# A hybrid mLSTM/HGRN2 encoder step: four weight units copied once to bfloat16 in DRAM and loaded from that copy

### What does this kernel compute?

```python
def _layer(x, ...):
    h = _rmsnorm(x, g_mix)
    proj = h @ w_in                                      # (B,T,N_IN)
    qk_pre, v_m, o_m, if_pre, f_h, i_h, q_h, g_h, gate_a, gate_b = jnp.split(proj, pts, axis=-1)
    ...                                                  # conv, chunkwise mLSTM -> hm
    hm = _rmsnorm(hm, g_mnorm).reshape(B, T, D_M) * jax.nn.sigmoid(o_m.astype(f32))
    y_a = hm.astype(x.dtype) @ w_branch_a
    ...                                                  # chunkwise HGRN2 -> oh
    oh = _rmsnorm(oh.reshape(B, T, D_H), g_hnorm) * jax.nn.silu(g_h.astype(f32))
    y_b = oh.astype(x.dtype) @ w_branch_b
    u = jax.nn.sigmoid(gate_a) * y_a + jax.nn.sigmoid(gate_b) * y_b
    x = x + u @ w_out
    h2 = _rmsnorm(x, g_ffn)
    x = x + jnp.square(jax.nn.relu(h2 @ w_ff1)) @ w_ff2
```

### What was edited?

The four output gate units (numbers 12 to 15) get a second home: eight internal DRAM tensors `wb`, one for each half, in bfloat16. While the loads of positions 14 to 17 of the order of units are issued (units for T1 and T2 together), each half's load is followed by one DMA from `wu` to `wb` on the same queue. When a later unit of the order is an output gate unit, its two halves are loaded from `wb` and not from `wu`. This holds for all four tiles, and each such load waits until its copy has landed.

```diff
+KEPT = [U_OM, U_OM + 1, U_GH, U_GH + 1]
+KEPT_AT = 14
...
+        if t == 0:
+            wb = [dram("wb", i, (128, 8 * 512), BF16) for i in range(2 * len(KEPT))]
...
+    WB = [new(f"dq_wb{i}", 16) for i in range(2 * len(KEPT))]
...
             if h >= NHALF:
                 pool.wait_ge(*W[i].at("w", h - NHALF))
                 pool.wait_ge(*pd.at("mm", unit_end[(h - NHALF) // 2]))
-            nc.gpsimd.dma_start(out=wslot[i][:].rearrange("p a b -> p (a b)"),
-                                in_=wu[order[h // 2], :, h % 2 * 4096:(h % 2 + 1) * 4096]).then_inc(*W[i]("w", h))
+            unit = order[h // 2]
+            if unit in KEPT:
+                k = 2 * KEPT.index(unit) + h % 2
+                pool.wait_ge(*WB[k].at("kept"))
+                nc.gpsimd.dma_start(out=wslot[i][:].rearrange("p a b -> p (a b)"), in_=wb[k]).then_inc(*W[i]("w", h))
+            else:
+                nc.gpsimd.dma_start(out=wslot[i][:].rearrange("p a b -> p (a b)"),
+                                    in_=wu[unit, :, h % 2 * 4096:(h % 2 + 1) * 4096]).then_inc(*W[i]("w", h))
+            k = h - 2 * KEPT_AT
+            if 0 <= k < 2 * len(KEPT):
+                nc.gpsimd.dma_start(out=wb[k], in_=wu[KEPT[k // 2], :, k % 2 * 4096:(k % 2 + 1) * 4096]).then_inc(*WB[k]("kept"))
```

### Where does the old version spend its time?

The page is one execution under the profiler, slowest core; times in us unless marked ns, Lnnn a source line. Parts: engine busy times, 40 slices in busy tenths (PEclk is TensorE's granted clock), DMA queues, the critical chain, the costliest instruction groups (busy, mean ns, idle before and its releaser), DMA issues.

```text
span 3968.8 us, 55938 instructions; the slowest of 8 cores (3939.0 to 3968.8 us)
## 1 busy us (share of the span) xinstructions
PE 3865.4 (97%) x22890; PEld 1893.7 (48%) x22890; DVE 1380.4 (35%) x2502; ACT 1330.5 (34%) x2505; POOL 263.0 (7%) x496
## 2 busy tenths in 40 slices
PE   7889999999999999999999999999999999999998
PEld 3444444445454444444544444454444455555554
DVE  4335674125234422143344322233542321411112
ACT  4446675104333322124333321142444311111112
POOL 0000000000000000000000000000000000000000
PEclk9999999999999999999999999999999999999999
DMA  9966479998999889999999999998998897777775
GB/s 190 200 160 162 108 156 200 193 172 160 175 173 164 161 158 188 186 180 163 169 167 167 157 179 194 182 169 156 182 172 172 167 206 133 132 143 137 130 134 126
DMA packets 122845, 657.47 MB, mean 166 GB/s; under 512 B 15012, under 2 KB 37540, under 8 KB 51940
## 3 DMA queue, kind: packets, MB, share of 16 engines
q0 software_dynamic: 70848, 514.92, 76.3%
q1 hardware_dynamic: 33000, 117.28, 9.0%
q10 hardware_dynamic: 18748, 21.70, 2.3%
HBM read 1106.84 MB, written 58.74 MB: 294 GB/s over the span
## 4 chain that ended last, share of the span: by engine, by line
PE 87%; DMA 8%; ACT 2%; DVE 2%; issue 0%; POOL 0%; ACTq 0%; SPq 0%; POOLq 0%; DVEq 0%
PE psb L957 49%; PE psb L977 31%; DMA wslot<-wu 5%; PE psb L965 2%; PE psb L974 1%; DMA hg<-xp 1%; DMA fS<-aa 1%; ACT rr L106 1%; DMA xt<-xp 1%; DMA iS<-aa 1%; PE psb L1075 1%; DVE rr L91 0%; PE psb L1154 0%; DMA rr<-gfin 0%; PE psb L1137 0%
## 5 line engine op out<-in xcount | busy, mean ns | idle before, releaser
L957 PE MATMUL psb<-ht,wslot 128*128 128x512 bf16 x4096 | 901.3, 381 | 16.1 <-DMA wslot<-wu 12.8
L977 PE MATMUL psb<-wslot,aa 128*128 128x512 bf16 x4096 | 900.2, 379 | 0.0
L957 PE MATMUL psb<-uh,wslot 128*128 128x512 bf16 x4032 | 886.7, 379 | 0.0
L957 PEld LDWEIGHTS psb<-ht,wslot 128*128 128x128 bf16 x4096 | 399.0, 98 | 494.8 <-issue 28.2
L977 PEld LDWEIGHTS psb<-wslot,aa 128*128 128x128 bf16 x4096 | 395.4, 98 | 464.7 <-issue 2.2
L957 PEld LDWEIGHTS psb<-uh,wslot 128*128 128x128 bf16 x4032 | 389.5, 98 | 457.1 <-issue 1.9
L1966 POOL DMA_DIRECT2D wslot<-wu x488 | 260.7, 539 | 3649.4 <-PE psb L957 1614.9
L91 DVE TENSOR_TENSOR xt<-psb,xt 128x512 f32<-128x512 f32 x320 | 221.0, 691 | 681.2 <-PE psb L977 681.1
L106 ACT ACTIVATE rq<-psb 128x512 f32<-128x512 f32 x256 | 152.5, 596 | 670.7 <-PE psb L957 662.6
L106 ACT ACTIVATE aa<-psb 128x512 f32<-128x512 f32 x160 | 95.4, 596 | 512.9 <-PE psb L957 507.4
L91 DVE TENSOR_TENSOR rr<-psb,aa 128x512 f32<-128x512 f32 x128 | 88.6, 692 | 512.0 <-PE psb L957 512.0
(11 more groups left out here) (227 smaller groups left out, 2819.6 us busy)
## 6 DMA issues: line engine op xcount, KB each, us to landing
wslot<-wu POOLq DMA_DIRECT2D x488, 1024.0 KB, 15.0
xt<-xp SPq DMA_DIRECT2D x25, 1024.0 KB, 22.3
yp<-xt SPq DMA_DIRECT2D x12, 1024.0 KB, 13.0
ht<-hS SPq DMA_DIRECT2D x20, 512.0 KB, 12.7
fS<-aa SPq DMA_DIRECT2D x8, 1024.0 KB
rr<-fS ACTq DMA_DIRECT2D x16, 512.0 KB, 20.0
vS<-aa SPq DMA_DIRECT2D x8, 512.0 KB
kS<-aa SPq DMA_DIRECT2D x8, 512.0 KB, 10.0
```

What stands on the lines that cost most here:

```text
L957: ins = nc.tensor.matmul(out, lhsT=w(kw0 + i, j * 128, (j + 1) * 128), rhs=src[:, :, kc, :] if src.blocked else src[:, kc, 0:n], start=(i ...
L977: ins = nc.tensor.matmul(PSF(bank_of(g), 0, 512, m), lhsT=src[:, b, kc, :] if src.blocked else src[:, kc, b * m:(b + 1) * m], rhs=w(kc, 0, ...
```

### How long did it take before?

| | |
|---|---|
| time, median of 3 | 3950.72 us (3950.55 to 3954.32) |
| profiled execution | 3969.91 us |
| its span (slowest core, core 6) | 3968.8 us |
| spans of the cores | 3939.0 to 3968.8 us |
| TensorE busy | 3865.4 us (97%) |
| VectorE, ScalarE busy | 35%, 34% |
| software DMA queue (weights) | 514.92 MB written, 76.3% of 16 engines |
| hardware DMA queue q1 | 117.28 MB, 9.0% |
| HBM read | 1106.84 MB |

### What did the forecast say?

TensorE was taken to set the end, stopping where the change acts only for late weight halves. Tile 0's gain of 7 + 2 us less 1.5 for copies gave about 7.5 us, so 3943 us, range 3932 to 3956 us.

### Faster or slower?

The kernel now needs 0.58% more time.

The kernel takes 3977.64 us (median of 5 runs) beside 3953.88 us before. The ratio is 1.0058, 95% interval 1.0039 to 1.0078: slower by 0.58%, about 23 us, where about 8 us less were forecast. (The profiled execution of the kernel before took 3969.91 us, longer than any of its five timed ones, so spans of single profiles are not compared here, only stretches within them.) Some executions of every kernel are longer, up to several hundred us, with the cores of one die or of both at a lower granted clock; the ratios leave them out, and so do the means where a profile caught one.

The account below looks back on a forecast made before the run.

Parts of the forecast that it names:

- the copies were charged 1 to 2 us: Units serving two tiles, DMA share 0.84 then 0.36: eight copies make one or two weight halves late, costing 1 to 2 us.
- the bound that the prediction had: Each of the eight added copies takes at least 6.2 us of DMA time, 50 us together.
- The rival: copies that take far longer than 6.2 us, and 3963 us: Copies delay weight halves and recurrence transfers; TensorE stops some 5 us at four units, clock falls; slower by over 0.2%: 0.16.
- A kept half, loaded in bfloat16, takes about 3 us: Output gate loads: 1 MB read and written at the plain queue's 3.0 us per MB, an estimate.
- The first tile (tile 0) wins its 7 us of idle time and 2 us of clock: Tile 0, 120 us from 640: 25 us less DMA time removes nearly all 7.0 us idle, plus about 2 us clock.
- Nothing is won in tile 1, since what is saved earlier can't be stored, nor in tiles 2 and 3: Tile 1's 4.06 us stall at 1640 stays, slots limiting how far the queue runs ahead; tiles 1 to 3 count nothing.

### Why was the prediction wrong?

The main cause: eight copies of 2 MB read and 1 MB written were put on the queue of the weights within 121 us, more than the DMA engines could do in that stretch beside the weights and the activations, and TensorE waited for weight halves queued behind them. From the issue of weight half 24 (of 488) to that of half 48 this costs 36 us, on every core (347.5 us before, 383.6 us after), and from half 48 to half 72, where the gates of the first prompt tile run, the cheaper loads give 14 us back (188.9 us before, 174.6 us after). Both together are 22 of the 23 us measured. With the copies alone, read by nobody, the kernel was slower by 0.99%; with cheap loads and one copy in place of eight it was faster by 0.34%.

**The step that failed: the copies were charged 1 to 2 us.** The prediction said that the copies fall where units serve two tiles, where the DMA share is 0.84 and then 0.36, and charged one or two late halves. Three things were wrong in it.

- *The sum was not made for the stretch that the copies really take.* They are issued with units 14 to 17 of the order, on core 0 between 311 and 433 us. From 310 to 480 us the DMA share was 0.60 before on core 0, 102 us of work in 170. With eight copies at 6.2 us, the bound that the prediction had, the work is 152 us; at the price that the runs show, 9 to 10 us, it is 174 to 181 us by estimate, more than the stretch is long. The two units that came late were needed 42 and 32 us after their issue, and a weight half now landed 46.1 us after its issue (median from 320 to 480 us, core 0), where it took 12.9 us before. At a share of 0.97 TensorE was busy for 139 of 170 us, at 0.85 to 0.89 for 163 to 166.
- *The price of a copy was set at its lower bound.* With the copies made but never read, the weight queue's packets took 79.3 us more than before from weight half 24 to half 72 (mean of the eight cores), 9.9 us for each copy, not 6.2. A second way gives an estimate near it: from 320 to 480 us the weight queue's packets took 73.0% of 160 us for 15.58 MB on core 0, 116.8 us for 14.9 transfers of 1.05 MB, and if eight of them are copies and 6.9 are loads at the 6.5 us that a load took in that stretch before (37.0% of 160 us for 9.1 of them), a copy took 9 us. Not all of it lies in the copy's own packets: with copies of half the size a full load beside them took 7.6 us, where it took 6.2 us before. A load reads 2.1 MB in 6.2 us, 338 GB/s, and a copy reads and writes 3.1 MB for 9 to 9.9 us, about 320 to 350 GB/s. So the copies cost by all the bytes that they move in DRAM, read and written, as far as this case shows; it is worked out from two kinds of transfer and was not measured by itself. The Trainium skill (HBM Reference, Specifications (TRN2)) gives an effective 358 GB/s of HBM for each core, the stack's bandwidth shared by two; both of the trace's rates lie under it. The size was tested: with copies of half the bytes at the same places the stretch lost 4 us, not 34.
- *The place in the queue was looked at only for the other side.* The copies stood ahead of and between the halves that TensorE needed next. The unit issued at 431 us, needed at 463, came at 481: on core 0 stalls of 3.0 and 18.1 us for weights, and 7.7 us for a transfer of the recurrence. The prediction let TensorE stop for late weight halves only; the transfers of the recurrence were in its rival, not in its sum. Issuing the copies behind both halves of their unit gave back 9 of 36 us, spreading them over eight units 17, both together 27, with no wait for a weight half left on any core; what stays is mostly one transfer of saved activations, `fS` on SyncE's queue, that lands late near 300 us and holds up the next transposes by 2.6 to 10.1 us. Then the kernel was faster than before, by 0.21% (0.10 to 0.32%).

The stalls cost more than their length: the granted clock was 0.87, 0.82 and 0.85 in the stretches of 40 us with them, and 0.50 (1.2 in place of 2.4 GHz) from 466 to 486 us, after TensorE had begun to wait at 463; the first 32 matmuls behind that wait took 9.59 us, the 32 behind the earlier one 7.07. Summed on core 0, 28.8 us of waits stand beside 37 us by which the time from half 30 to half 48 grew (227.4 to 264.5 us), so about 8 us are slower matmuls and smaller things.

**The rival: copies that take far longer than 6.2 us, and 3963 us.** The prediction's own rival was the right mechanism: copies ahead of the next halves and of the recurrence's transfers, and a falling clock. It priced 5 us of stall at each of four units; the runs had 36 us in all, and the kernel took 3977.64 us. A copy did not take far longer than 6.2 us, though, but about 1.5 times that; with eight of them in one stretch this was enough. No row of the kernel before priced a DRAM-to-DRAM copy, and the sum used the lower bound as the value.

**A kept half, loaded in bfloat16, takes about 3 us.** Right. From 1470 to 1490 us of the kernel after, where mostly kept loads run, the weight queue moved 3.10 MB in 39.6% of 20 us, 2.7 us for a half of 1.05 MB. Tile 0's eight kept loads took 26.8 us off the queue's packet time (378.8 us with the copies made but not read, 352.0 us after, both from half 24 to half 72), where 25 were forecast.

**The first tile (tile 0) wins its 7 us of idle time and 2 us of clock.** The mechanism was right and the size too small: 14.3 us. On core 0, TensorE had waited 10.4 us for weights from 640 to 760 us and now waits for none, and the 7.0 us were read from one core and one window of 120 us; the stretch from half 48 to 72 begins earlier, and core 0 was idle for 2.2 us more from 560 to 640 us. With cheap loads and one copy the same stretch took 174.1 us, so the gain is the loads' own.

**Nothing is won in tile 1, since what is saved earlier can't be stored, nor in tiles 2 and 3.** Right: all that runs behind tile 0's gates took 3118.1 us with the kept loads and 3118.2 us with the copies but no kept loads. The stall in tile 1's third branch unit, about 170 us behind the kept loads, is still there: 3.18 us before and 4.25 us after on core 0. Behind the kept loads, the DMA share on core 0 fell to 0.51 from 1480 to 1500 us, idle time that nothing used, and was 0.92 from 1500 to 1660. The row that the step was read from was thin, though: the share of 0.88 from 1480 to 1500 us before was that of core 6, and core 0 had 1.00 there.

### What carries over to other kernels?

Before moving bytes to a stretch with DMA time to spare, add up that stretch and no longer one: its busy time, plus the new transfers at a price that counts the bytes read and written in DRAM, against its length; and leave room, since here a share of 0.97 came with TensorE idle for a sixth of the time and 0.89 did not. Put work that is not urgent behind the urgent loads of the same queue and in small portions; the same eight copies cost 36 us packed together ahead of urgent loads, and 9 us spread out behind them. Look at every queue for what may come late, not at the one that is changed alone. Bytes saved where the load queue is not behind are worth nothing if buffers limit how far it may run ahead.

### What did the runs show of the hardware that was not expected?

- A DRAM-to-DRAM copy on GpSimd's queue that turns 2.1 MB of float32 into 1.05 MB of bfloat16 added 9 to 10 us of the 16 DMA engines' time, about 1.5 times the 6.2 us of a load of the same data to SBUF; a bfloat16 load of 1.05 MB took 2.7 us. Full loads beside copies of half the size took 7.6 us each; what makes them dearer was not tested.
- Copies on the weight queue also held up transfers of other queues. The Trainium skill (DMA: Bandwidth & Descriptors, "Issuing engines are not separate DMA queues") says that DMAs run on the same 16 engines and interleave, whichever engine started them. The trace agrees: on core 0, from 320 to 480 us, `rr<-fS`, issued by ScalarE, landed after 5.3 us before and after 49.5 us with the copies. The kernels before and after, DMA issues of that stretch:

```profile
wslot<-wu POOLq DMA_DIRECT2D x10, 1024.0 KB, 12.9
...
rr<-fS ACTq DMA_DIRECT2D x3, 512.0 KB, 5.3
```

```profile
wslot<-wu POOLq DMA_DIRECT2D x8, 1024.0 KB, 46.1
...
rr<-fS ACTq DMA_DIRECT2D x2, 512.0 KB, 49.5
```
